# Latent attention in a diffusion backbone: the rope part of the scores over all 128 partitions, with two zero-padded copies of the rope key

### Which function is being tuned?

```python
H_C, NOPE_C, ROPE_C, V_C, Q_LORA, KV_LORA = 8, 128, 64, 128, 384, 256
SEQ, DEC_SEQ, PAST_LEN = 128, 512, 128

def mla_project(h, w_in, q_norm, kv_norm, w_uq, cos, sin):
    B, L, _ = h.shape
    cq, ckv, kr = split_cols(h @ w_in, (Q_LORA, KV_LORA, ROPE_C))
    q = (rmsnorm(cq, q_norm) @ w_uq).reshape(B, L, H_C, NOPE_C + ROPE_C)
    ckv = rmsnorm(ckv, kv_norm)
    if cos is not None:
        q = jnp.concatenate([q[..., :NOPE_C], apply_rope(q[..., NOPE_C:], cos, sin)], axis=-1)
        kr = apply_rope(kr, cos, sin)
    return q.transpose(0, 2, 1, 3), ckv, kr

def mla_keys_values(ckv, kr, w_ukv):
    B, L, _ = ckv.shape
    kv = (ckv @ w_ukv).reshape(B, L, H_C, NOPE_C + V_C)
    k = jnp.concatenate([kv[..., :NOPE_C], jnp.broadcast_to(kr[:, :, None, :], (B, L, H_C, ROPE_C))], axis=-1)
    return k.transpose(0, 2, 1, 3), kv[..., NOPE_C:].transpose(0, 2, 1, 3)

def softmax_attend(q, k, v):
    s = jnp.einsum('bhqd,bhkd->bhqk', q, k).astype(f32) * (q.shape[-1] ** -0.5)
    p = jax.nn.softmax(s, axis=-1)
    return jnp.einsum('bhqk,bhke->bhqe', p, v.astype(f32))
```

### Which lines change?

The rope products of the scores read all 128 partitions of the query tile (two heads' rope queries) and of a key whose other half is zero. `half_of` are two columns of existing constant masks: ones on partitions 0 to 63, and ones on 64 to 127. After the splits of the keys VectorE multiplies the two parts of the rope key by the second column into a new pair, for the odd heads, and by the first column in place, for the even heads. The new pair stands in the ring slot of the fourth block of the output projection's weights, whose load therefore waits for the last head's scores, as the other three wait for theirs. TensorE waits for two more signals before the attention.

```diff
--- before.py
+++ after.py
@@ -266,6 +266,7 @@
         qr_lo = [fh[0][:, 4 + c, :] for c in range(4)]
         kr_hi, kr_lo = arena_x[:, 22272:22272 + TK], arena_x[:, 23040:23040 + TK]
         qrope = chunks(15104, 2, T)
+        half_of = [cst[:, C_LVL + 12 * P + ROPE:C_LVL + 12 * P + ROPE + 1], cst[:, C_LVL + 13 * P:C_LVL + 13 * P + 1]]
         o_hi, o_lo = fh[1], exact(0, HC, T)
         oohi = [arena_x[:, base:base + WB] for base in (7680, 9984, 13824, 15872)]
         pC = tmp[:, 0:2 * T].rearrange("p (b t) -> p b t", b=2)
@@ -450,7 +451,7 @@
             if held:
                 pstage, pj = loads[held[0]][4](held[1])
                 full(sync, pstage, pj, held[2])
-            if stage == "oo" and 2 * turn + j < 3:
+            if stage == "oo":
                 full(sync, "att1", plan_c.index(("scores", (4 * turn + 2 * j + 1) * NT + NT - 1, 0)))
             if stage == "moe":
                 src = I["w_mgu"][bass.ds(expert * EC + j, 1), :, :]
@@ -465,6 +466,11 @@
                 return wring_x[:, s, c % 2 * TK:(c % 2 + 1) * TK]
             base = (23808, 19968)[c - 6]
             return arena_x[:, base:base + TK]
+
+        def kr_odd():
+
+            s, _ = wuse("oo", 1, 1)
+            return [wring_x[:, s, i * TK:(i + 1) * TK] for i in range(2)]
 
         def load_stage(sync, stage):
             each, turns = loads[stage][2:4]
@@ -1048,9 +1054,10 @@
             return [(qT[r, h, t * P:(t + 1) * P], kT[r, h, a:b])]
 
         def mla_scores(h, t, st_, a, b):
-            r, m, q = slice((h % 2) * ROPE, (h % 2 + 1) * ROPE), h // 2, slice(t * P, (t + 1) * P)
+            m, q = h // 2, slice(t * P, (t + 1) * P)
+            hi, lo = kr_odd() if h % 2 else (kr_hi, kr_lo)
             return [(qn_hi[:, h, q], kn_hi[:, h, a:b]), (qn_hi[:, h, q], kn_lo(h)[:, a:b]), (qn_lo[:, h, q], kn_hi[:, h, a:b]),
-                    (qr_hi[r, m, q], kr_hi[r, a:b]), (qr_hi[r, m, q], kr_lo[r, a:b]), (qr_lo[m][r, q], kr_hi[r, a:b])]
+                    (qr_hi[:, m, q], hi[:, a:b]), (qr_hi[:, m, q], lo[:, a:b]), (qr_lo[m][:, q], hi[:, a:b])]
 
         def diff_out(st, h, t, src):
             return nc.vector.tensor_copy(hT[:, H + h, t * P:(t + 1) * P], src)
@@ -1852,6 +1859,9 @@
                     kn_lo(c).rearrange("p (b n) -> p b n", b=2), pair(s, TK // 2),
                     kn_hi[:, c, :].bitcast(F32).rearrange("p (b n) -> p b n", b=2), ALU.subtract
                     ).then_inc(ps_free[s], 1)
+            for both, odd in zip((kr_hi, kr_lo), kr_odd()):
+                st.then(nc.vector.tensor_scalar(odd, both.bitcast(F32), half_of[1], None, ALU.mult))
+                nc.vector.tensor_scalar(both, both.bitcast(F32), half_of[0], None, ALU.mult).then_inc(rope_lo_ready, 1)
             for t in range(NT + 1):
                 s = full(dve, "vv", t)
                 nc.vector.tensor_copy(vC[:, t, :], ps[:, s, :]).then_inc(ps_free[s], 1)
@@ -2475,7 +2485,7 @@
             pe_odd_qkv()
             done(pe, "vv", NT)
             done(pe, "uqn", HC - 1)
-            pe.wait_ge(rope_lo_ready, 5)
+            pe.wait_ge(rope_lo_ready, 7)
             done(pe, "kn", HC - 1)
             att1[0]()
             done(pe, "att1", len(plan_c) - 1)
```

### What does the profiler show before the change?

One profiled execution on the slowest core, in us unless ns is written; L12 is line 12 of the kernel. 1 busy time (PEld: TensorE's weight loads), 2 busy tenths in 40 slices (PEclk: granted clock), 3 DMA queues, 4 the chain that ended last, 5 costly groups with the idle time before them and its releaser, 6 DMA issues.

```text
span 2581.9 us, 35367 instructions
## 1 busy us (share of the span) xinstructions
PE 2305.9 (89%) x14334; PEld 2017.9 (78%) x14335; DVE 1057.6 (41%) x1537; ACT 888.7 (34%) x1259; POOL 479.7 (19%) x266
## 2 busy tenths in 40 slices
PE   6999887848898999989998999969998899998994
PEld 4896665538767999989965587968898888897893
DVE  2521264445723222232113455232335777744534
ACT  3321244212114111131032134124345666644444
POOL 0100002463002000020000000024223454523321
PEclk8989987759999999989999899969999999999997
DMA  6121003940431222211210000017547878866655
GB/s 286 51 90 49 33 25 132 336 176 11 170 114 49 82 69 80 67 45 68 84 56 19 1 33 34 1 49 274 176 172 273 324 307 330 344 227 236 247 190 170
DMA packets 70078, 353.68 MB, mean 137 GB/s; under 512 B 12112, under 2 KB 17872, under 8 KB 37296
## 3 DMA queue, kind: packets, MB, share of 16 engines
q1 hardware_dynamic: 65200, 337.28, 35.5%
q0 software_dynamic: 4736, 14.26, 1.5%
HBM read 318.06 MB, written 33.46 MB: 136 GB/s over the span
## 4 chain that ended last, share of the span: by engine, by line
PE 62%; issue 15%; POOL 9%; DVE 7%; ACT 4%; DMA 3%; SPq 0%; POOLq 0%; DVEq 0%; ACTq 0%
PE ps L580 58%; POOL wring_x L2002 6%; PE ps L717 1%; PE ps L984 1%; ACT arena L1036 1%; POOL tmp L1202 1%; DVE tmp L1487 1%; POOL tmp L1200 1%; POOL arena_x L1689 1%; DVE tmp L1427 1%; DMA xT<-in_x 1%; DVE att L1006 1%; DMA wring<-in_w_mod 1%; POOL rows L2185 0%; ACT hT L708 0%
## 5 line engine op out<-in xcount | busy, mean ns | idle before, releaser
L580 PE MATMUL ps<-arena_x,hT_x 128*128 128x256 f32 (+1 forms) x2536 | 355.8, 293 | 34.3 <-issue 34.3
L580 PE MATMUL ps<-arena_x 128*128 128x320 f32 (+3 forms) x1698 | 361.5, 352 | 17.0 <-DVE arena_x L1976 8.9
L2002 POOL TENSOR_TENSOR wring_x<-wring,arena_x 128x2048 fp32r<-128x2048 f32 (+1 forms) x60 | 284.2, 4745 | 459.1 <-ACT arena_x L1996 459.0
L580 PEld LDWEIGHTS ps<-arena_x,hT_x 128*128 128x128 f32 x2536 | 329.0, 199 | 38.6 <-issue 36.6
L580 PEld LDWEIGHTS ps<-arena_x 128*128 128x128 f32 (+1 forms) x1698 | 279.2, 192 | 65.5 <-issue 31.6
L1996 ACT ACTIVATE arena_x<-wring 128x2048 fp32r<-128x2048 f32 x153 | 284.2, 1857 | 100.4 <-DMA wring<-in_w_mgu 100.4
L2002 DVE TENSOR_TENSOR wring_x<-wring,arena_x 128x2048 fp32r<-128x2048 f32 (+1 forms) x90 | 215.3, 2401 | 81.3 <-ACT arena_x L1996 81.3
L580 PE MATMUL ps<-hT,wring 128*128 128x320 f32 x832 | 233.4, 443 | 12.1 <-ACT hT L708 10.6
L580 PEld LDWEIGHTS ps<-hT,wring 128*128 128x128 f32 x832 | 162.1, 195 | 83.6 <-issue 20.2
L580 PE MATMUL ps<-tmp_x,arena_x 128*128 128x320 f32 x1024 | 165.9, 314 | 6.0 <-ACT hT L708 6.0
L580 PEld LDWEIGHTS ps<-tmp_x,arena_x 128*128 128x128 f32 x1024 | 156.7, 192 | 6.7 <-issue 6.5
(11 more groups left out here) (305 smaller groups left out, 3188.9 us busy)
## 6 DMA issues: line engine op xcount, KB each, us to landing
wring<-in_w_mgu SPq DMA_DIRECT2D x105, 1024.0 KB, 6.0
wring<-in_w_mod SPq DMA_DIRECT2D x48, 1024.0 KB, 9.5
wring<-in_w_mdn SPq DMA_DIRECT2D x30, 1024.0 KB, 5.6
wring<-in_w_gu SPq DMA_DIRECT2D x22, 1024.0 KB, 4.8
wring<-in_w_mdn SPq DMA_DIRECT2D x20, 768.0 KB, 5.2
wring<-in_w_ev SPq DMA_DIRECT2D x14, 1024.0 KB, 5.0
rows<-hT SPq DMA_DIRECT2D x1, 12288.0 KB, 34.5
wring<-in_w_dn SPq DMA_DIRECT2D x16, 704.0 KB, 4.1
```

The lines of the kernel that those rows point to most:

```text
L580: return nc.tensor.matmul(out, lhsT, rhs, start=first, stop=last)
L2002: eng.tensor_tensor(wslot_x[s][:, 0:size], wslot[s][:, 0:size], whi[b % 6][:, 0:size].bitcast(F32), ALU.subtract).then_inc(ready, 1)
```

### How long did it take before?

| | |
|---|---|
| time, median of 3 runs | 2578.08 us (2575.83 to 2585.19) |
| the profiled execution's own time | 2584.36 us |
| its span in the profile | 2581.9 us |
| mean granted TensorE clock | 0.926 |
| TensorE matmul (PE) busy | 2305.9 us (89%) |
| TensorE weight load (PEld) busy | 2017.9 us (78%) |
| VectorE (DVE) busy | 1057.6 us (41%) |
| ScalarE (ACT) busy | 888.7 us (34%) |
| GpSimd (POOL) busy | 479.7 us (19%) |
| TensorE's share of the chain that ended last | 62% |

### What did the forecast say?

The prediction took TensorE to bound the attention except in the last head. Latent groups' 16.8 us and prompt groups' 1.4 us summed to 18 us, a little more if the clock is low at the start: 2559 us, 2552 to 2566.

### Did it help?

The edit saved 0.9% of the run time.

| | before | after |
|---|---|---|
| time, median | 2578.08 us | 2559.26 us (2556.58 to 2564.72) |
| span of the profiled execution | 2581.9 us | 2556.5 us |
| attention, first score to the start of the output projection | 154.87 us | 129.51 us |
| granted clock in that stretch | 0.94 | 1.00 |

The ratio is 0.991, 95% interval 0.9891 to 0.993: 23 us less (18 to 28). The difference of the medians is 18.8 us, that of the two profiled executions 25.4 us. The next lines show that the attention alone is 25.4 us shorter. The stretch ahead of it is 2.7 us shorter (it starts at 1459.14 instead of 1461.80 us) and the one behind the output projection 2.6 us longer, which cancel.

What follows compares the result with a forecast made beforehand.

Steps and rivals of the forecast that it cites:

- The mechanism: In the score groups: at each of two row-count changes per group the weight load is no longer hidden, 0.36 us per group.
- The gain per score group: Latent score groups of seven heads: 0.30 us kept of 0.36 us each, 56 groups, 16.8 us.
- The prompt group: Seven prompt score groups: about 0.2 us less each, adding 1.4 us.
- The step that was wrong: Latent attention: the chain of waits runs almost wholly through TensorE except in the last head; shorter score groups shorten the kernel.
- The last head: Last head of the attention: no gain, because VectorE is the chain there, with its own weight splits.
- The clock: Start of the attention: a little more than the 18 us gain if the clock is low there.
- What was added: Four VectorE operations, 2 to 4 us together, delay value copies that idle 12.7 us waiting for TensorE; they stay hidden.
- The later load of the fourth weight block: Output projection's fourth weight load moves to the end of the last scores; used some 40 us on, so hidden.
- The way to the other side: Through the attention: fuller array halves granted clock; group 1.76 us instead of 1.24, 37 us more, 2615 us; chance 0.04.

### Why was the prediction right, and where one of its steps was wrong?

The forecast was 2559 us (2552 to 2566), 19 us under before; measured were 2559.26 us, and by the ratio 18 to 28 us less. The mechanism held, but that the time came out within 0.3 us is luck: two errors in the heads offset each other, and the clock's share was not in the sum.

**The main cause.** TensorE lost time whenever its stream went from products over 128 rows to products over 64 rows or back, and the change takes those switches out of the scores. Two runs show it. With the rope products back over 64 rows, and everything else of the change kept, the ratio to before was 1.0005 (0.9985 to 1.0025): the whole gain was gone. With the kernel before merely reordered, so that the 64-row products of an item's two halves stand together and each item has two switches instead of four, the time fell by 10 us (0.9961, 0.9943 to 0.9978) and a head by 1.25 us, which is 0.16 us a switch. In that reordered kernel the step from one 64-row product to the next is 0.14 or 0.15 us, the same as between 128-row products, so it isn't the small product that is slow. The prediction's reading, that at a switch the weight load is no longer hidden, holds: before the change the trace has 127 waits of some 0.2 us ahead of weight loads in the attention, 64 in the reordered kernel and none after the change. The Trainium skill says in "TensorEngine Tiling (Array Packing)", section "Key Properties", that changing the tiling mode drains TensorE; the trace fits that, with steps of 0.23 to 0.26 us around each switch instead of 0.15 us.

**The gain per score group: right, a little small.** The prediction read 0.36 us in the distance of starts (1.24 us against six products at 0.147 us) and kept 0.30 us, since the step behind the f32 values would stay. The two groups of a latent item fell from 1.24 and 1.30 us to 0.96 and 0.88 us: 0.28 and 0.42 us, 0.35 us on average; the step behind the values did stay. The prompt group fell by 0.28 us, from 1.08 to 0.80 us (its last step, behind which the transposes now wait, taken as the one before it), where 0.2 was forecast. Four items of 0.70 us and 0.28 us make 3.08 us a head.

**The step that was wrong: that TensorE alone would go on setting the pace of the first seven heads.** A head shortened by 2.51 us (18.03 to 15.52), not by 3.08. The chain after the change runs, item after item, through VectorE's maximum, ScalarE's exponential, VectorE's normalisation and output split, and the transposes wait for it; before, that was so in the last head only. With half of the normalisation left out on VectorE after the change, a head shortened by another 0.34 us (15.52 to 15.18) and the idle time before the transposes fell from 17.3 to 11.7 us; the same left out in the kernel before left a head at 18.0 us. So in these heads the loop had slack before the change and is a limit behind it. Of the 0.57 us a head between 3.08 and 2.51 us, the run shows 0.34 us to be this loop's; the rest was not tried. The forecast of 2.6 us a head (eight groups of 0.30 and 0.2) came close by luck, because a group that gave more and a loop that took some back, which it didn't see, offset each other.

**The last head: right.** From the maximum of its second item on it is bound by VectorE, with the weight splits in the loop. From there to the output projection it took 18.57 us before (1598.10 to 1616.67) and 18.58 us after (1570.07 to 1588.65).

**The clock: under-sized.** The prediction gave "a little more" if the clock was low at the attention's start. In the profiled execution of before the granted clock fell to half, 1.2 GHz, some 2.5 us after the first score, and stayed there for about 17 us; TensorE had stood idle 1.3 us ahead of that first score. After the change it stood at full, 2.4 GHz, all through the attention, with the same 1.3 us of idle time ahead. The first head went from 22.76 to 12.95 us, 9.8 us, of which 2.5 us are what every other head gained too: an estimate of 7.3 us for the clock. The half clock came in all five profiled kernels with 64-row products in the first head, among them the changed kernel with that head alone put back to 64 rows (a first head of 22.75 us), and in none of three with 128 rows there. Its length varies: with all rope products put back to 64 rows the stretch was about 10 us and the first head 19.68 us, an estimate of 4 us. So the sum of the profiled difference is 15.1 us for heads two to seven, 9.8 us for the first and 0.4 us at the end, 25.3 of 25.4 us.

How much the clock is worth in other executions is known only roughly. With the first head alone over 128 rows and the others over 64, which should have kept all of the clock's gain and one head's share, the times fell by 3.9 us (0 to 7.5), not by the 7 to 10 us expected of it, although its profiled execution had no half clock in its first head. The profile shows one execution of each kernel, and the one of before took 6.3 us more than that kernel's median, so its half-clock stretch need not be typical. Each run's span and mean granted clock give a rough estimate: span times clock is what the run would take at full clock throughout, and the rest is what the lower clock took. That is 2389 and 193 us on average over the 32 runs of the kernel before that were timed beside the experiments, and 2371 and 187 us over the five after the change, each uncertain by 1 to 2 us: some 17 us for the products and some 6 us for the clock. With the first head alone over 128 rows it is 2386 and 191 us, against 2388 and 194 us in the 13 runs of before beside it, so about 3 us for the clock.

Row count is not all that moves the clock. With the first head alone back at 64 rows and the last head at 128, it fell to half for about 3.4 us at the end of the last head, which took 25.1 us instead of 23.5; what decides such a fall is not shown.

**What was added: right.** Four operations of 0.61 or 0.62 us, 2.5 us, delayed the value copies on VectorE, whose idle time ahead of them fell from 12.7 to 10.4 us while TensorE's start of the attention did not move (87.70 us from the projections' start before, 87.64 after). The later load of the fourth weight block did not show either: the output projection took 56.59 us before and 56.58 after.

**The way to the other side: did not come.** A fuller array was to bring the granted clock down to half through the attention. The clock went the other way, from 0.94 to 1.00 in that stretch.

### What carries over to other kernels?

Look at the distance between the starts of matmuls, not at their durations or at the busy share: TensorE was busy 98% of this stretch while over a quarter of the score groups' time (0.35 of 1.27 us) went to switching between 64 and 128 rows. Zeros in the unused half, where they remove such a switch, cost no time that showed here; where padding has no room, putting products of one row count next to each other gives part of it, here 10 us for two lines. And before summing a gain over all items, time the loop through the other engines once: the forecast of a bound engine holds only down to the length of the next chain.

### What did the runs show of the hardware?

A product of 64 rows with 320 columns is issued as fast as one of 128 rows (0.14 to 0.15 us), and each switch of the row count costs 0.16 us (by the reordered kernel's heads) to 0.19 us (by the steps), spread over two steps: the step into the new row count, 0.23 to 0.24 us, and the one behind it, 0.25 to 0.26 us, instead of 0.147 us each. The weight load behind a switch starts with its product instead of 0.14 us ahead of it. In eight profiled executions the granted clock fell to half at the start of the attention only where its first products had 64-row ones among them (five against three), though TensorE's recorded busy share there was 100%: a busy share in the profile does not tell that the clock will hold. In stretches of 3 us at half clock TensorE was busy for all 3.00 us, with 9 to 16 matmuls; at full clock and with 128 rows there were up to 27. At the end of the last head the clock fell to half for about 3.4 us in three of the eight, once with all of that head's products over 128 rows.
